# An expert stage written out for a round, with 17 places for weight slabs instead of 12

### What does this kernel compute?

```python
def hierarchical_moe(xn, w_group, w_router, w_gate, w_up, w_down):
    ...
    group_p = jax.nn.softmax((xt @ w_group).astype(jnp.float32), axis=-1)
    group_w, group_id = lax.top_k(group_p, 1)
    expert_logits = (xt @ w_router).astype(jnp.float32).reshape(T, N_GROUPS, EXPERTS_PER_GROUP)
    in_group = jnp.take_along_axis(expert_logits, group_id[:, :, None], axis=1)[:, 0]
    top_logits, local_id = lax.top_k(in_group, TOP_K_IN_GROUP)
    gates = group_w * jax.nn.softmax(top_logits, axis=-1)
    ...
    def expert_block(args):
        xb, e = args
        h = jax.nn.silu(xb @ w_gate[e]) * (xb @ w_up[e])
        return h @ w_down[e]
    ...
def first_block(...):
    h = x
    for l in range(DEPTH):
        h = h + hybrid_mixer(rms_norm(h, attn_norm[l]), ...)
        h = h + hierarchical_moe(rms_norm(h, ffn_norm[l]), ...)
    return rms_norm(h, final_norm)
```

### Which lines change?

- 17 places instead of 12, four of them in `r1`, two in the split buffers `w_hi` and `w_lo`, which now are one tensor.
- TensorE, ScalarE and VectorE run one written-out program of 32 experts in a round, without the loop over pairs; the transfers run in halves of 16 experts (48 slabs).
- The inputs are gathered for two pairs (256 columns) ahead of the first expert, and for the other two after experts 8 to 11, and ScalarE writes them straight to `xp`. The slot matrix is turned pair by pair, and the gates of the slots come behind the first expert's gate and up matmuls.
- The sums of pairs and the gathers share bank 3 of `ps_v`, the turned hidden rows have bank 2 alone (before: banks 2 and 3; the sums went through `ps_o`).
- The banks are declared free as soon as the slot matrix is issued; before, after the gates' arithmetic.
- Each transfer waits for the reader of its place: gate matmuls, up matmuls or down matmuls.

```diff
-SLOTS_E = 12
+SLOTS_E = 17
...
+            if i < 5:
+                return part(r3, (i - 1) * SLAB, SLAB)
+            if i < 9:
+                return part(r1, (i - 5) * SLAB, SLAB)
+            return {13: w_places[:, STAGES * HALF:STAGES * HALF + SLAB],
+                    14: w_places[:, HALF:HALF + SLAB],
+                    15: part(r3, 0, SLAB), 16: xs.rearrange("p t d -> p (t d)")}[i]
...
# TensorE
                     pe.wait_ge(m["sg_ready"], r + 1)
-                    for b in range(2):
-                        bank = take_v()
-                        ...
-                    for k in range(KD):
-                        ...
-                        bank = take_v() if k % 2 else take_a()
-                        for u in range(TT):
-                            for i in range(2):
-                                last = mm(bank, xn[i][:, u, k * P:(k + 1) * P], sg_r[:, u, :],
-                                          start=(u == 0 and i == 0), stop=(u == TT - 1 and i == 1))
-                    with pe.Fori(0, PAIRS) as p:
-                        ...
+                    for b in range(4):
+                        if b == 1:
+                            pe.wait_ge(m["t_free"], r * EXPERTS + 1)
+                        expert_input(0, b, bank_e(("input", 0, b), 3 - b % 2, min(b, 1)))
+                    for j in range(EXPERTS + 2):
+                        p, i = divmod(j, PER_PAIR)
+                        if j < EXPERTS:
+                            gate_up(j)
+                            if j == 0:
+                                group_gates()
+                            if p and 2 <= i < 6:
+                                pair_sum(p - 1, i - 2)
+                            if i == 6:
+                                turned_slots(p)
+                        if 1 <= j <= EXPERTS:
+                            turn_hidden(j - 1)
+                        if j >= 2:
+                            down(j - 2)
+                        if PER_PAIR <= j < PER_PAIR + 4:
+                            expert_input(1, j - PER_PAIR, bank_e(("input", 1, j - PER_PAIR)))
...
+                    def expert_input(half, b, bank):
+                        for kk in range(2):
+                            k = 2 * b + kk
+                            for u in range(TT):
+                                for i in range(2):
+                                    last = mm(bank[:, kk * 256:(kk + 1) * 256], xn[i][:, u, k * P:(k + 1) * P],
+                                              sg_r[:, u, half * 256:(half + 1) * 256],
+                                              start=(u == 0 and i == 0), stop=(u == TT - 1 and i == 1))
+                        last.then_inc(m["e_full"], 1)
...
# VectorE
                 slot_matrix()
+                ve.sem_inc(m["e_free"], 1)
+                ve.sem_inc(m["v_free"], 2)
+                ve.sem_inc(m["hs_ready"], 2)
+                ve.sem_inc(m["t_free"], 1)
+                ve.sem_inc(m["y_free"], 2)
...
-                v_.tensor_tensor(gl, oh1, oh2, ALU.add)
-                ve.drain().then_inc(m["v_free"], 4)
...
+                v_.tensor_tensor(gl, oh1, oh2, ALU.add).then_inc(m["gates_in"], 1)
...
# SyncE, the transfers
-                    else:
-                        old, back = (n - SLOTS_E, 0) if n >= SLOTS_E else (n - SLOTS_E + 3 * PER_PAIR, 1)
-                        oj, ow = PAIR_SLABS[old]
-                        if ow == 2:
-                            sp.wait_ge(m["down_done"], (c - back) * PER_PAIR + oj + 1)
-                        else:
-                            sp.wait_ge(m["t_full"], (c - back) * PER_PAIR + max(oj, 1))
...
+            def wait_for_reader(l, c, n):
+                j, what = HALF_SLABS[n]
+                sp.wait_ge(moe[l][("a_full", "v_full", "down_done")[what]], c * HALF_ROUND + (j + 1))
...
+                for n, (j, what) in enumerate(HALF_SLABS):
+                    if n >= SLOTS_E:
+                        wait_for_reader(l, c, n - SLOTS_E)
+                    elif not isinstance(c, int):
+                        wait_for_reader(l, c - 1, last_of_place(n))
+                    elif slab_of(l, n) is not None:
+                        sp.wait_ge(*slab_read[max(i for i in range(static.n) if i % SLABS == slab_of(l, n))])
+                    elif n == 2:
+                        sp.wait_ge(o_full, 2 * TT * (l + 1))
+                    elif n == 8:
+                        sp.wait_ge(xs_ready, 8 * l + 4)
+                    elif n == 13:
+                        sp.wait_ge(*halves_read[l])
+                    elif n == 15:
+                        sp.wait_ge(*logits_read[l])
+                    elif n == 16:
+                        sp.wait_ge(xn_ready, l + 1)
```

More of the change, by code:

```diff
@@ L154, in build @@
         xT = (sb("xT_hi", [P, KD, SEQ], F32R), sb("xT_lo", [P, KD, SEQ], F32R))
+        with nc.sbuf_tensor("w_places", [P, 2 * STAGES * HALF], F32) as places:
+            w_places = places[(slice(None),) * 2]
         w_hi, w_lo = sb("w_hi", [P, STAGES, HALF], F32R), sb("w_lo", [P, STAGES, HALF], F32R)
@@ L217, in slab_of @@
                 return ((l + 1) * MIXER_SLABS - 6 + i) % SLABS
-            if 6 <= i < 10:
-                return ((l + 1) * MIXER_SLABS - 10 + i) % SLABS
+            if 9 <= i < 13:
+                return ((l + 1) * MIXER_SLABS - 13 + i) % SLABS
             return None
@@ L240, in build @@
         sg = sg_r.bitcast(F32)
[L241 to L247, removed]
+        ys = part(r2, 0, 1, D)
+        sgT_pair = part(r2, 1024, SEQ)
+        xp = part(r2, 1280, 3, KD * P).rearrange("p b (k s) -> p b k s", k=KD)
+        slot_gates = part(r2, 4352, EXPERTS)
+        silu_g = part(r2, 4384, 2, D_EXPERT)
+        hs = part(r2, 4896, 2, D_EXPERT)
+        hm = part(r2, 5408, 2, 2, SLOTS)
         gates = part(r2, 0, 24, SEQ)
@@ L305, in build @@
         cmx = route[:, 288:292]
+        ex_of = route[:, 292:310].rearrange("p (t n) -> p t n", t=TT)
         bn = route[:, 0:48].rearrange("p (t h s) -> p t h s", t=TT, h=4)
@@ L342, in build @@
             moe.append({n: sem(f"moe{l}_{n}") for n in (
[L343 to L346, removed]
+                "a_full", "a_free", "v_full", "v_free", "t_full", "t_free", "e_full", "e_free", "sg_ready", "exp_ready",
+                "gates_in", "hs_ready", "h_ready", "down_done", "y_free", "pe_done", "act_done", "dve_done", "turn_go")})
             moe[l]["full"] = [sem(f"moe{l}_full{i}") for i in range(SLOTS_E)]
-        A_IN, V_IN, V_OUT = 4, 7, 4
         PER_PAIR = 2 * PER_GROUP
[L351 to L358, removed]
-            if j >= 2:
-                PAIR_SLABS.append((j - 2, 2))
-        SLAB_AT = {what: n for n, what in enumerate(PAIR_SLABS)}
+        HALF_ROUND = EXPERTS // 2
+        HALF_SLABS = []
+        for j in range(HALF_ROUND + 2):
+            if j < HALF_ROUND:
+                HALF_SLABS += [(j, 0), (j, 1)]
+            if j >= 2:
+                HALF_SLABS.append((j - 2, 2))
+        SLAB_AT = {what: n for n, what in enumerate(HALF_SLABS)}
+        THROUGH_E = [("input", 0, b) for b in range(4)]
+        for j in range(EXPERTS):
+            p, i = divmod(j, PER_PAIR)
+            if j == 0:
+                THROUGH_E.append("gates")
+            if p and 2 <= i < 6:
+                THROUGH_E.append(("sum", p - 1, i - 2))
+            if i == 6:
+                THROUGH_E.append(("turned", p))
+            if PER_PAIR <= j < PER_PAIR + 4:
+                THROUGH_E.append(("input", 1, j - PER_PAIR))
+        E_AT = {what: n for n, what in enumerate(THROUGH_E)}
+        E_ROUND = len(THROUGH_E) + 4
+        XP_OF = (0, 1, 0, 2)
         plan = []
@@ L376, in build @@
         logits_read = []
+        halves_read = []
         turn_banks = []
@@ L770, in mixer1 @@
                 output_half(1)
+                halves_read.append((v_full, nv.n))
                 router_input(2)
@@ L846, in mixture @@
-                    with pe.Fori(0, PAIRS) as p:
[L847 to L884, removed]
-                            if j == 0:
[L886 to L893, removed]
-                            last.then_inc(m["down_done"], 1)
-                        def combine(t):
-                            for n in range(2):
-                                if t == 0:
-                                    pe.wait_ge(m["y_free"], c * 4 + 2)
-                                pe.wait_ge(m["comb_free"], c * 4 + 2 * t + n + 1)
-                                mm(ps_o[:, n, :], sgT_pair[:, t * P:(t + 1) * P], ys[:, 0, n * BANK:(n + 1) * BANK],
-                                   start=True, stop=True).then_inc(m["comb_full"], 1)
-                        pe.wait_ge(m["in_act"], (r + 1) * A_IN)
-                        pe.wait_ge(m["xp_ready"], r * (PAIRS + 1) + p + 1)
-                        for j in range(PER_PAIR + 2):
-                            if j < PER_PAIR:
-                                gate_up(j)
-                            if 1 <= j <= PER_PAIR:
```

(192 more changed lines are left out.)

148 lines of the change are left out of this document (11 added, 137 removed).

### What does the profiler show before the change?

One profiled execution on the slowest core, in us unless ns is written; L12 is line 12 of the kernel. 1 busy time (PEld: TensorE's weight loads), 2 busy tenths in 40 slices (PEclk: granted clock), 3 DMA queues, 4 the chain that ended last, 5 costly groups with the idle time before them and its releaser, 6 DMA issues.

```text
span 1929.7 us, 29530 instructions
## 1 busy us (share of the span) xinstructions
PE 1650.2 (86%) x11460; PEld 1361.9 (71%) x11460; DVE 760.8 (39%) x1601; ACT 681.0 (35%) x1155; POOL 795.7 (41%) x332
## 2 busy tenths in 40 slices
PE   5988798886988798886988987998979888879896
PEld 5868453444867553444988987997869888879885
DVE  4454410113454410114693434314348734441243
ACT  2443110112433211112436643454433566335442
POOL 2412000002512000003865556687857554658784
PEclk8988799998988899998999988999989998989998
DMA  6214299996214299996443325354534333345450
GB/s 242 79 64 175 99 421 422 422 422 251 99 66 175 109 422 422 422 422 260 177 151 110 113 107 208 131 186 164 196 110 175 132 110 110 107 188 180 157 187 22
DMA packets 55904, 386.54 MB, mean 200 GB/s; under 512 B 6256, under 2 KB 7664, under 8 KB 10480
## 3 DMA queue, kind: packets, MB, share of 16 engines
q1 hardware_dynamic: 55792, 385.01, 51.2%
HBM read 383.94 MB, written 1.05 MB: 200 GB/s over the span
## 4 chain that ended last, share of the span: by engine, by line
PE 55%; DMA 12%; DVE 11%; PEld 7%; ACT 5%; DVEq 4%; issue 4%; POOL 1%; PEldq 1%; ACTq 0%; SPq 0%
DMA slabs<-in_w_up 7%; PE ps_a L864 7%; PE ps_a L481 7%; PE ps_a L482 7%; PE ps_a L483 7%; PE ps_v L481 5%; PE ps_v L482 4%; PE ps_v L483 4%; DMA r<-in_w_up 4%; PEld ps_v L481 2%; PEld ps_v L483 2%; PE ps_o L595 2%; PEld ps_v L482 2%; PE ps_o L891 2%; DVE ps_o L1849 2%
## 5 line engine op out<-in xcount | busy, mean ns | idle before, releaser
L1993 POOL TENSOR_TENSOR w_lo<-slabs,w_hi 128x1024 fp32r<-128x1024 f32 x328 | 795.5, 2433 | 1110.9 <-ACT w_hi L1053 1109.8
L1053 ACT CAST w_hi<-slabs 128x1024 fp32r<-128x1024 f32 x328 | 341.0, 1045 | 373.1 <-PE ps_v L483 262.5
L481 PE MATMUL ps_a<-xT_hi,w_hi 128*128 128x256 f32 (+1 forms) x1360 | 391.1, 288 | 5.7 <-POOL w_lo L1993 5.6
L482 PE MATMUL ps_a<-xT_lo,w_hi 128*128 128x256 f32 (+1 forms) x1360 | 385.9, 284 | 0.0
L483 PE MATMUL ps_a<-xT_hi,w_lo 128*128 128x256 f32 (+1 forms) x1360 | 385.5, 283 | 0.0
L481 PE MATMUL ps_v<-w_hi,xT_hi 128*128 128x256 f32 (+2 forms) x768 | 255.0, 332 | 43.1 <-DVE xT_lo L1398 19.5
L481 PEld LDWEIGHTS ps_a<-xT_hi,w_hi 128*128 128x128 f32 (+1 forms) x1360 | 261.9, 193 | 9.9 <-POOL w_lo L1993 6.4
L482 PEld LDWEIGHTS ps_a<-xT_lo,w_hi 128*128 128x128 f32 (+1 forms) x1360 | 261.7, 192 | 1.5 <-issue 1.4
L483 PEld LDWEIGHTS ps_a<-xT_hi,w_lo 128*128 128x128 f32 (+1 forms) x1360 | 261.6, 192 | 0.0
L482 PE MATMUL ps_v<-w_lo,xT_hi 128*128 128x256 f32 (+2 forms) x768 | 252.2, 328 | 0.0
L483 PE MATMUL ps_v<-w_hi,xT_lo 128*128 128x256 f32 (+2 forms) x768 | 251.9, 328 | 0.0
(11 more groups left out here) (262 smaller groups left out, 2426.7 us busy)
## 6 DMA issues: line engine op xcount, KB each, us to landing
slabs<-in_weights SPq DMA_DIRECT2D x162, 1024.0 KB, 4.8
slabs<-in_w_down SPq DMA_DIRECT2D x40, 1024.0 KB, 23.1
slabs<-in_w_gate SPq DMA_DIRECT2D x32, 1024.0 KB, 19.4
r<-in_w_gate SPq DMA_DIRECT2D x32, 1024.0 KB, 21.5
r<-in_w_up SPq DMA_DIRECT2D x32, 1024.0 KB, 21.5
slabs<-in_w_up SPq DMA_DIRECT2D x24, 1024.0 KB, 23.0
r<-in_w_down SPq DMA_DIRECT2D x16, 1024.0 KB, 23.1
xs<-in_w_up SPq DMA_DIRECT2D x8, 1024.0 KB, 25.1
```

Of the source, the lines that this page charges most:

```text
L481: mm(o, w[0], y[0], start=start, stop=False, skip_group_check=True)
L482: mm(o, w[0], y[1], start=False, stop=False, skip_group_check=True)
L1053: nc.scalar.copy(w_hi[:, j % STAGES, 0:n].rearrange("p (k n) -> p k n", n=src.shape[2]), src).then_inc(hi_ready, 1)
L1993: nc.gpsimd.tensor_tensor(lo, src, hi.bitcast(F32), ALU.subtract).then_inc(lo_ready, 1)
```

### What were the times without the change?

| | us |
|---|---|
| median of 3 runs | 1930.11 |
| range | 1929.9 to 1931.08 |
| the profiled execution, its own time | 1931.52 |
| its span in the trace | 1929.7 |
| TensorE matmul busy | 1650.2 (86%) |
| DMA packets' time, share of 16 engines' span | 51.2% |

### What was expected?

Transfers were taken to bound the expert stages, with the queue idle before them. Earlier starts of 18 + 16 us plus 24.8 for slabs, less 2, gave 57 us: 1930 to 1873 us, 8 in 10 between 1861 and 1890.

### Did it help?

The kernel now needs 2.7% less time.

The changed kernel takes 1877.47 us (median of 4 runs, 1875.93 to 1878.65) against 1930.43 us (4 runs): 53.0 us less, a ratio of 0.9725 with a 95% interval of 0.9714 to 0.9737. The profiled execution took 1875.93 us; its span is 1873.5 us.

The account below looks back on a forecast made before the run.

Parts of the forecast that it names:

- The transfers set the end of the stage: Expert stage: an expert's three slabs take 7.46 us at 422 GB/s, while TensorE repeats an expert every 5.59 us.
- Five more slabs on chip ahead of the hole, 5 x 2.485 = 12.4 us a stage: Ahead of each expert stage: five more slabs loaded before the queue stops leave 12.4 us less transfer behind the hole.
- The queue starts 18 us sooner in the first stage and 16 in the second: Hole ahead of the stages: first place given back near 215 us instead of 233.4, 18 us; second stage some 16.
- Early waits for places, 1 us a stage: Start of each expert stage: transfers waiting for places may cost 1 us each, 2 us off the gain.
- The sum, 57 us: Both expert stages: 18 + 16 + 24.8 less 2 gives 57 us, 1930 to about 1873 us.
- TensorE and the transfers nearly tie at the end, 411 against 412 us: First stage's end: TensorE's work ends near 411 us, the loads near 412, so little beyond the DMA's gain is possible.
- The way it could have ended slower, one bank for the turned hidden rows and one for sums and gathers stalling every expert: Expert stages: bank stalls at 8.5 us an expert, some 30 us longer each, about 1990 us; slower given 0.04.

### Why was the prediction right?

The main cause of the 53.0 us (1930.4 to 1877.5): the expert stages were bound by their transfers, and ahead of each stood a hole in which the queue of transfers lay idle. The change moves five slabs from behind that hole to in front of it, and shortens the hole from 39.6 to 18.8 us in the first stage and from 36.3 to 18.8 in the second. Taking parts of the change back shows it. With 12 places in place of 17 and all else as changed the kernel took 1903.3 us, so 25.8 us of the gain are the places. With the places of gate and up slabs given back by the later transpose it took 1886.8 us (9.3 us), and with the gather of the inputs held back until the gates' arithmetic was done 1885.9 us (8.4 us). With all three taken back it took 1921.5 us, 44.1 us more, while the three sum to 43.5. The last 8.9 us belong to the rest: half of the gather moved behind the first experts, turns and copies out of its way. That run spread over 7 us, so this last number is rough, and how it divides stays open.

- **The transfers set the end of the stage.** Right. With half of every down slab left unloaded and TensorE's work the same, the kernel before fell from 1930.8 to 1873.1 us. The prediction took 422 GB/s for the steady stretch; the changed kernel moves 419 to 421 there, at a DMA share of 1.01. The queue was full, so the gain could come only from an earlier start or from fewer bytes behind the hole. The Trainium skill, "DMA: Bandwidth & Descriptors", section Bandwidth, gives 425 GB/s for a transfer of 16 MB with one core at work; the traces agree within 1.5%.
- **Five more slabs on chip ahead of the hole, 5 x 2.485 = 12.4 us a stage.** Right: with 12 places and all else as changed the kernel took 25.8 us longer, 12.9 us a stage, while the hole was as short as with 17 (18.7 us).
- **The queue starts 18 us sooner in the first stage and 16 in the second.** A little too small. The first expert came at 209.9 us, where 210 to 211 was forecast, and its gate matmuls took 3.7 us and not 4.5: the prediction put them at the low clock, while the granted clock was 0.62 of full in the ten microseconds before 210 and 1.00 in those after. So the first slab behind the hole was issued at 213.55 us and not near 215, 19.8 us sooner than before. Measured from the last slab ahead of it, the first slab behind the hole comes 20.8 us sooner in the first stage (39.6 to 18.8); in the second stage 17.5 us sooner (from 630.28 to 666.62 before, 36.3 us, and from 601.32 to 620.10 after, 18.8 us).
- **Early waits for places, 1 us a stage.** Too small, and not the whole of what was left out. From the first slab behind the hole to 230 us the changed kernel moved 2.06 + 3.65 = 5.71 MB in 16.45 us, where 422 GB/s would have moved 6.94: 2.9 us short, since each pair of slabs then waits for one expert's matmuls. The kernel before, which had two experts' places free at once, was 1.5 us short in a stretch as long (2.12 + 4.25 = 6.37 of 7.01 MB). That is 1.4 us more a stage. From the first slab behind the hole to the last down matmul the changed kernel is 9.6 us shorter in the first stage (205.3 in place of 214.9) and 9.7 in the second, where the forecast was 12.4 less 1, so 11.4. Where the rest of the difference, about 1.4 us a stage, lies was not traced.
- **The sum, 57 us.** Close, in part by luck. The medians are 53.0 us apart and the two traces 56.2: 19.8 + 9.6 us up to the end of the first stage, and 17.1 + 9.7 from there to the end of the second (first slab behind the hole 201.2 us behind the end of the first stage in place of 218.3). The starts of the queue bring 2.9 us more than the 18 and 16 forecast, and the stretches behind them 3.5 us less than the two times 11.4; these two errors nearly cancel.
- **TensorE and the transfers nearly tie at the end, 411 against 412 us.** This step failed. With half of every down slab left unloaded the changed kernel took 1860.3 us, 17.2 us less: TensorE's own work ends 8.6 us a stage ahead of what the transfers allow. With the halved slabs TensorE's last down matmul starts at 407.8 us of the trace, 3 us ahead of the 411 forecast. With whole slabs it starts at 418.9, 7 us behind the 412 forecast for the loads, which left out the work behind the last loads: when TensorE starts on the last expert's gate and up slabs, the down matmuls of the last three experts still lie ahead, and it takes 9.1 us more (from 409.8 to 418.9 us; before the change also 9.1, from 439.2 to 448.3). That tail is the same in both kernels and falls out of their difference, so the forecast time did not suffer; the near tie would have misled about what is left to gain.
- **The way it could have ended slower, one bank for the turned hidden rows and one for sums and gathers stalling every expert.** Did not happen: the row of one expert on VectorE repeats after 5.09 + 0.49 = 5.58 us, before after 5.59, and TensorE is busy from 280 to 360 us without a gap. No row of the trace before stands behind the 8.5 us an expert that the forecast put on this case.

The median is 53.0 us below before and the two spans are 56.2 us apart. The profiled execution of the kernel before took 1931.5 us, 1.1 above its median, and that of the changed kernel 1875.9, 1.5 below; the four runs of the changed kernel lie in two pairs, at 1875.9 and 1876.3 and at 1878.6 and 1878.7.

### What carries over to other kernels?

Where a stage is bound by its transfers, look at what the queue does in the time ahead of it, and not only at the stage. Here a hole in the transfers of 39.6 us stood ahead of 84 slabs. Each slab moved in front of it was worth its full transfer time (12.9 us for five, where 12.4 was the sum), and each microsecond cut from it most of itself: a hole longer by 5.3 and 5.5 us in the two stages cost 9.3 us, one longer by 4.6 and 5.8 us cost 8.4. Buffers that are idle just then, even of other stages, gave the largest part (25.8 us here); next comes whatever stands between the last prefetch and the first place given back. Leaving out part of the bytes with the instructions unchanged (here half of every third slab) tells in one run how long the transfers hold the compute engines back, if the engines no longer wait in it: 57.7 us before, 17.2 us after.

### What did the runs show of the hardware?

TensorE's idle time understated what its waits cost. Before the change it summed to about 26 us from 280 to 450 us, but with half of every down slab left unloaded the stage ended 30.5 us sooner (448.3 to 417.8), 0.4 us of which lie ahead of its first gate matmul. One part of the difference is the clock, here in the trace before (0.96 is the granted clock):

```profile
320.00:360.00 40.00, 36.61 (x244) 18.71 (x246) 6.80 (x12) 5.06 (x12) 0.00 (x0) 0.96 1.01 421
```

Behind the longest wait, 2.8 us up to 332.4 us, seven gate matmuls start 0.43 us apart and not 0.215 (the granted clock of 330 to 335 us was 0.70), which is about 1.5 us more that counts as busy. The other part stays open in its size. The Trainium skill, "Trainium Kernel Development and Optimization", section Performance Expectations, calls matmul busy time "a bad metric for how close a kernel is to roofline, because matmuls are pipelined". The trace agrees that they overlap: a gate matmul lasts 379 ns and the next starts 0.215 us behind it, so by an estimate from these two figures each of the 14 waits for a slab is about 0.16 us longer than the gap that shows, 2.3 us in all.

The granted clock went to its upper level, 2.4 GHz, sooner after the change, where the gather begins at 202.3 us instead of behind the gates' arithmetic. In the 10 us from 200 us it was 0.50 before the change, with 3.45 us of matmuls, and 0.62 after it, with 6.51 us. After the change single gather matmuls of 256 columns took 0.21 us from start to start until 207.5 us and 0.12 us from then on; before it, those of 512 columns took 0.43 us until 212.6 us and 0.23 from then on.
